# A two-layer encoder trunk on eight cores: five rearrangements at the seams, and softmax weights transposed by transfers instead of by TensorE

## The chip, the cores and the metric

One Trainium2 chip, 8 cores. Each core computes one batch element of 8 on its own, with its own copy of the weights; nothing passes between cores. The time is device microseconds of the slowest core, and the profile shown is that of the slowest core (core 5) of one execution.

## What is computed

Per batch element: 4096 positions of width 1024, and 256 memory tokens. In the order of the work:

- Layer 0 (`L0`): RMSNorm, one input projection (1024 to 2048), a gated spatial mix on 128-position blocks on one half of it and a causal convolution of 31 taps with LayerNorm and swish on the other, output projection, residual.
- Layer 1 (`L1`): RMSNorm, projection to 512, a complex state-space scan over the positions (32 groups of 16 channels, 64 states each), GELU, projection to 2048 with a sigmoid gate, residual.
- After each layer: cross attention of 4 heads into the memory (`C0`, `C1`), and a SwiGLU feed-forward of hidden width 2816 (`F0`, `F1`). At the end RMSNorm (`FN`).

```
x = x + mix(rmsnorm(x))
x = x + cross_attention(rmsnorm(x), rmsnorm(mem), wq, wk, wv, wo)
x = x + (silu(xn @ w_gate) * (xn @ w_up)) @ w_down
```

## The kernel before, in words

The work goes in passes over 8 tiles of 512 positions: `L0`, `C0`, `F0`, the odd layer, `C1`, `F1`. The residual stream x lives in DRAM as f32 (2 MB per tile) and comes in and goes out in four transfers of 512 KB; five SBUF slots (xA to xE) hold tiles, and `slot` (line 48) says which tile of which pass sits where. Matmuls are bf16 with 512 columns, f32 sums in the 8 PSUM banks, which are taken in turn (`Banks`, `open`, line 682). Every engine runs an order written out by hand: `tensor` (737) for TensorE, `scalar` (1125) for ScalarE, `vector` (1455) for VectorE, `gpsimd` (493) for GpSimd with all weight loads (f32 in DRAM, cast to bf16 on the way), `sync` (328) for the SyncE queue with x in and out and the small shuffles. Semaphores tie them; an engine waits in its own order.

Places that matter here:

- Start. GpSimd builds four blocks of the convolution matrix (line 499 and 500) and then issues the first weight loads (503). SyncE reorders the convolution's input and output between partitions by 16 transfers of 32 KB each, SBUF to SBUF (`shuffle`, 309; `unshuffle`, 316). VectorE computes the tables of the state-space layer (`turn`, 1593; `dve_last_turn`, 1703) and the normed memory (`dve_memory`, 1511) between its parts of tiles 0 and 1 (`dve_even`, 1744).
- Folding. During tiles 2 to 7 of `L0`, wk and wq, and wv and wo, are multiplied into the memory (16 folds, `FOLDS`, 43), so that attention needs only two products per tile: the scores, xn times `cm`, and the output, `cvw` times the transposed weights `cpt`.
- The turn from `L0` to `C0`. Tile 0 of `C0` is loaded into xC, whose place is used by the folds until the last one is done; its norm comes between the last output projections and the last convolution. Then follow the scores of tile 0 and the norm of tile 1.
- Attention (`pe_cross`, 954; `pe_ahead`, 946). For tile u: TensorE transposes the weights (`pe_turn`, 930: 4 blocks of 128 positions, each 8 transposes of 128x128 by the identity), makes the scores of tile u+1 (64 matmuls), then the output of tile u (`cvo`, 64 matmuls). ScalarE copies the transposed weights from PSUM to `cpt` (`act_turn`, 1321), takes the exponentials of tile u+1 (`act_exp`, 1310) and the squares of the tile after it. VectorE takes maxima, and writes the weights `cp` (`dve_weights`, 1797); that of a block may only write when the block's transposes of the tile before are done.
- The tables of the state-space layer are made on VectorE between the tiles of `C0` (`dve_tables`, 1542), in `zt` and `w2t`, which GpSimd clears first (542, 550). Transposed by TensorE and copied by ScalarE they go to DRAM from `w1ra` and `w1rb`.
- The first feed-forward's weights `wgu` come in 11 pieces (`load_gu`, 675). Pieces 4 and 5 lie where `w1rb` is, and wait until that is stored.
- Odd layer (`sync_odd`, 452): SyncE reorders GELU's output `gys` to `gy` by 16 transfers per tile, sends u, loads the normed x (`xl`) and, from tile 4 on, the x of `C1`.
- The end. After the last down projection: residual add, squares (ScalarE), their running sum (GpSimd, `pool_presum`, 711), one matmul, rstd, 8 scalings, the store.

## Time and profile before

| | us |
|---|---|
| median of 3 runs | 3283.64 |
| runs | 3281.16, 3283.64, 3525.70 |
| the profiled execution, slowest core by its own time | 3281.64 |
| its span in the profile (core 5) | 3280.0 |
| spans of the 8 cores | 3258.1 to 3280.0 |
| TensorE busy (matmuls) | 3122.4, 95% of the span |
| VectorE, ScalarE, GpSimd busy | 1389.0, 1155.1, 415.2 |

How to read it: an engine's busy time is the union of its instructions, and matmuls overlap, so the start of the next says more than the end of one. Idle time of an engine off the chain costs nothing. In a row of the timeline the last bracket is the engine's idle time before the row, and what was inferred to end it; a wait on several things can carry the name of the wrong one.

### The profile page before, as it was taken

Reading aid. Unit: us, or ns where it says so; the run is one execution under the profiler, and the core shown is the slowest. Engines: PE = TensorE matmul, PEld = TensorE weight load, DVE = VectorE, ACT = ScalarE, POOL = GpSimd, SP = SyncE. Lnnn points to the kernel's source line nnn. Section 1 sums busy time; section 2 is a strip of 40 time slices with the busy share of each in tenths; the row PEclk is TensorE's granted clock in tenths of the full one; section 3 lists DMA queues with packets and bytes.
Section 4 is the critical chain, followed back from the end, with each engine's and each line's share of the span. In section 5 each row is a group of like instructions: output and inputs, shape, how many; then the busy total and the mean of one; then the engine's idle time right before and its main releaser. Section 6 shows DMA issues by size and latency. Waiting matters only on the chain.

```text
span 3280.0 us, 49450 instructions; the slowest of 8 cores (3258.1 to 3280.0 us)
## 1 busy us (share of the span) xinstructions
PE 3122.4 (95%) x17213; PEld 1515.9 (46%) x17213; DVE 1389.0 (42%) x2373; ACT 1155.1 (35%) x2257; POOL 415.2 (13%) x429
## 2 busy tenths in 40 slices
PE   6799998899999999999999897899999999999998
PEld 3455565344444444444444554344444444444443
DVE  7644444788322223223223986566322223223222
ACT  4465555454313213222321333555213122222311
POOL 2111110100112012111210110000001011100100
PEclk9899999999999999999999998999999999999999
DMA  8577776533971021201114667585701001101100
GB/s 181 145 173 168 179 194 199 148 120 134 222 131 52 26 65 39 65 26 52 52 42 154 149 140 174 99 217 167 188 12 52 32 21 52 52 1 52 52 26 26
DMA packets 115167, 334.32 MB, mean 102 GB/s; under 512 B 33856, under 2 KB 46400, under 8 KB 107760
## 3 DMA queue, kind: packets, MB, share of 16 engines
q1 hardware_dynamic: 93456, 228.53, 21.6%
q0 software_dynamic: 21472, 102.64, 17.3%
q8 instruction: 146, 2.39, 0.3%
q14 instruction: 93, 0.76, 0.1%
HBM read 250.59 MB, written 125.63 MB: 115 GB/s over the span
## 4 chain that ended last, share of the span: by engine, by line
PE 81%; DVE 7%; DMA 4%; ACT 3%; issue 3%; SPq 2%; POOL 0%; DVEq 0%; ACTq 0%; POOLq 0%
PE ps L730 75%; SPq L319 2%; PE ps L878 2%; DMA scr_w<-w1rb 1%; ACT sq L1105 1%; DMA gy<-gys 1%; DVE xn L1443 1%; PE ps L787 1%; PE ps L703 1%; DMA l_wi<-l_w_in 1%; PE ps L937 1%; DVE cst L1794 1%; DVE cp0a L1805 0%; PE ps L804 0%; DVE rotp L1580 0%
## 5 line engine op out<-in xcount | busy, mean ns | idle before, releaser
L730 PE MATMUL ps<-xn,wgu 128*128 128x512 bf16 x5632 | 1227.1, 380 | 8.1 <-DMA wgu<-ffn_gu 5.0
L730 PEld LDWEIGHTS ps<-xn,wgu 128*128 128x128 bf16 x5632 | 551.6, 98 | 677.6 <-issue 16.0
L1842 DVE TENSOR_TENSOR hid<-scr,ps 128x512 bf16<-128x512 f32 x352 | 241.9, 687 | 915.5 <-PE ps L730 601.1
L730 PE MATMUL ps<-hid,wdn 128*128 128x512 bf16 x2816 | 610.7, 379 | 0.0
L1363 ACT ACTIVATE scr<-ps 128x512 f32<-128x512 f32 x352 | 210.2, 597 | 1041.9 <-PE ps L730 1041.5
L730 PEld LDWEIGHTS ps<-hid,wdn 128*128 128x128 bf16 x2816 | 275.4, 98 | 331.8
L1452 DVE TENSOR_TENSOR xB<-xB,ps 128x512 f32<-128x512 f32 x168 | 113.5, 686 | 367.5 <-PE ps L730 365.5
L730 PE MATMUL ps<-cm,xn 128*128 128x512 bf16 x1024 | 231.0, 383 | 8.6 <-DVE xn L1443 5.4
L730 PE MATMUL ps<-cpt,cvw 128*128 128x512 bf16 x1024 | 229.3, 383 | 7.5 <-ACT cpt L1331 7.5
L730 PE MATMUL ps<-xn,l_wi 128*128 128x512 bf16 x832 | 189.5, 387 | 21.3 <-DVE scr L1786 13.5
L722 POOL TENSOR_TENSOR rstd<-sq 128x512 f32<-128x512 bf16 x29 | 33.4, 1152 | 1190.6 <-ACT sq L1105 1157.3
L722 POOL TENSOR_TENSOR rstd<-rstd,sq 128x512 f32<-128x512 f32 x145 | 167.3, 1154 | 123.5 <-ACT sq L1105 115.5
L1452 DVE TENSOR_TENSOR xA<-xA,ps 128x512 f32<-128x512 f32 x104 | 70.3, 686 | 231.2 <-PE ps L730 230.8
L730 PEld LDWEIGHTS ps<-cm,xn 128*128 128x128 bf16 x1024 | 100.2, 99 | 132.2 <-issue 19.7
L730 PEld LDWEIGHTS ps<-cpt,cvw 128*128 128x128 bf16 x1024 | 100.1, 99 | 130.5 <-issue 14.4
L1105 ACT ACTIVATE sq<-xA 128x512 bf16<-128x512 f32 x232 | 130.2, 622 | 68.8 <-PE ps L703 40.5
L1318 ACT ACTIVATE ce<-ps,cst 128x256 f32<-128x256 f32 x256 | 118.5, 473 | 84.4 <-DVE cst L1794 68.0
L1363 ACT ACT_TABLE_LOAD x30 | 38.5, 1283 | 286.6 <-PE ps L730 284.2
L730 PEld LDWEIGHTS ps<-xn,l_wi 128*128 128x128 bf16 x832 | 82.9, 100 | 119.8 <-issue 29.9
L730 PE MATMUL ps<-gy,l_wo 128*128 128x512 bf16 x512 | 120.6, 397 | 13.6 <-DMA gy<-gys 6.4
L703 PE MATMUL ps<-sq,ones_bf 128*128 128x512 bf16 x216 | 74.3, 402 | 58.3 <-ACT sq L1105 41.8
L1443 DVE SCALAR_TENSOR_TENSOR xn<-xA,gv,rstd 128x512 bf16<-128x512 f32 x168 | 113.1, 746 | 21.8 <-ACT rstd L1123 21.6
(270 smaller groups left out, 2853.0 us busy)
## 6 DMA issues: line engine op xcount, KB each, us to landing
scr_res<-xB SPq DMA_DIRECT2D x68, 512.0 KB, 5.9
xA<-scr_res SPq DMA_DIRECT2D x52, 512.0 KB, 6.9
xB<-scr_res SPq DMA_DIRECT2D x52, 512.0 KB, 7.1
wgu<-ffn_gu POOLq DMA_DIRECT2D x22, 1024.0 KB, 15.1
scr_res<-xA SPq DMA_DIRECT2D x36, 512.0 KB, 2.8
xA<-x SPq DMA_DIRECT2D x32, 512.0 KB, 12.9
xB<-x SPq DMA_DIRECT2D x32, 512.0 KB, 10.2
scr_res<-xC POOLq DMA_DIRECT2D x32, 512.0 KB, 7.7
```

The costliest lines, as they stand in the source:

```text
L319: sp.dma_start(out=dst[32 * j:32 * j + 32, ph], in_=src[32 * ph:32 * ph + 32, 4 * j:4 * j + 4, :]).then_inc(sg.up(key, 16), 16)
L703: pe.matmul(pb, self.ones_bf[:], self.sq[:, dc % 4, :], start=dc == 0, stop=dc == 7).then_inc(P.up(("sqr",) + key + (dc,)))
L722: g.tensor_tensor(o, self.sq[:, 0, :] if dc == 1 else acc, self.sq[:, dc % 4, :], ALU.add).then_inc(G.up(("pre",) + key + (dc,)))
L730: i = pe.matmul(pb, lhs(k), rhs(k), start=k == 0, stop=k == n - 1)
L787: k = pe.matmul(pb[:, j * 256:j * 256 + 256], self.fp[:, dc, j * 128:j * 128 + 128], self.memn[n // 8][:, dc, :], start=dc == 0, stop=dc == 7)
L878: n = pe.matmul(pb[:, j * 128:(j + 1) * 128], self.conv[:, b, m].rearrange("p s c -> p (s c)"), hs[:, b, 32 - 4 * m:160 - 4 * m], start=m ...
L1105: a.activation(self.sq[:, dc % 4, :], self.x[s][:, dc, :], AF.Square).then_inc(A.up(("sq",) + key + (dc,)))
L1318: a.activation(ce[:, b % 2, k * 256:(k + 1) * 256], pb[:, h * 256:(h + 1) * 256], AF.Exp, bias=self.cst[:, 0, b % 2, k:k + 1], accum_out=s ...
L1363: a.activation(self.scr[:, hc % 2, :], self.bank_of(("ga", li, u, hc)), AF.Silu).then_inc(A.up(("ev", "ga", li, u, hc)))
L1443: v.scalar_tensor_tensor(self.xn[:, dc, :], self.x[s][:, dc, :], self.gv[:, gc + dc:gc + dc + 1], self.rstd[:], ALU.mult, ALU.mult).then_i ...
L1452: v.tensor_tensor(x, x, self.bank_of(key), ALU.add).then_inc(V.up(("x", ps, i, dc)))
L1842: v.tensor_tensor(self.hid[:, hc, :], self.scr[:, hc % 2, :], self.bank_of(("up", li, u, hc)), ALU.mult).then_inc(V.up(("hid", li, u, hc)))
```

## The change

1. Start: GpSimd builds two blocks before the weight loads and one after them; VectorE builds the other 13. The 16 transfers of the first shuffle and of the first unshuffle are split in two halves, one issued by SyncE and one by GpSimd. The mask product `gw` is made earlier. VectorE's turns of the tables and the normed memory move from tile 0 to tile 1: the memory to the place where the last turn was, turns 4, 8 and 16 around the statistics, the last turn between the residual adds. The first fold moves from place "a" to "b" of tile 2, and one goes to "b" of tile 7.
2. Slots: `C0`'s tile 0 goes to xA and tile 1 to xC. The sums of squares of tile 1 move behind the scores of tile 0. `cm` and `cvw` are loaded apart.
3. `zt` and `w2t` are cleared by transfers that read a small zeroed tile 16 times, instead of by GpSimd's memsets.
4. Loads: `w1rb` moves by 4 KB, so that piece 4 of `wgu` waits for `w2t`'s store only; order now 3, 4, 6, 5, 7, 8. The 8 transfers of `kab` go behind the down weights. In the odd layer `xl` 6 and 7 get places of their own, and x of `C1`'s tile 0 is loaded at tile 3 instead of 4. TensorE, ScalarE and VectorE do the first hidden chunk of `F0`'s tile 0 ahead of the output of `C0`'s last tile.
5. The last tile's down projections run in two halves of 256 positions (352 matmuls of 256 columns for 176 of 512). Residual, squares and sums of the first half are done during the second; the squares are summed by 8 matmuls of 256 columns per half instead of by GpSimd. Scalings and stores are per half (8 stores of half the size).
6. Softmax weights: `pe_turn` is gone. ScalarE's queue issues one transposing transfer per block, from `cp` (128x1024 bf16, 256 KB) straight to `cpt`; 64 in all, in the same place of ScalarE's order. `cvo` and VectorE's next write of `cp` wait for the landing.

The core of the diff:

```diff
-FOLDS = {2: ("a", "b", "c"), 3: ("a", "b", "c"), 4: ("a", "b", "c"), 5: ("a", "b", "c"), 6: ("a", "b", "c"), 7: ("a",)}
+FOLDS = {2: ("b", "c"), 3: ("a", "b", "c"), 4: ("a", "b", "c"), 5: ("a", "b", "c"), 6: ("a", "b", "c"), 7: ("a", "b")}
...
-        return (2, 0, 4, 1, 2, 0, 1, 2)[i]
+        return (0, 2, 4, 1, 2, 0, 1, 2)[i]
...
-                  at("xl2", [128, 8, T], BF16, 170)]
-            self.xl = [xl[k] for k in (0, 1, 2, 0, 1, 2, 0, 3)]
+                  at("xl2", [128, 8, T], BF16, 170), at("xl3", [128, 8, T], BF16, 178)]
+            self.xl = [xl[k] for k in (0, 1, 2, 0, 1, 2, 3, 4)]
...
-            self.w1r = [at("w1ra", [128, 4, 8, 128], BF16, 24), at("w1rb", [128, 4, 8, 128], BF16, 36)]
+            self.w1r = [at("w1ra", [128, 4, 8, 128], BF16, 24), at("w1rb", [128, 4, 8, 128], BF16, 40)]
...
-                    self.load_x(sp, "C0", 1, ("L0", i))
+                    self.load_x(sp, "C0", 0, ("L0", i))
...
-                self.unshuffle(sp, self.bs, self.bsh, self.bs_in, i - 1)
+                self.unshuffle(sp, self.bs, self.bsh, self.bs_in, i - 1, (0, 1) if i == 1 else LOW)
...
-                self.shuffle(sp, self.hsh[:].rearrange("p b n t -> p b (n t)")[:, :, 32:160], self.hb, self.hsh_in, i)
+                self.shuffle(sp, self.hsh[:].rearrange("p b n t -> p b (n t)")[:, :, 32:160], self.hb, self.hsh_in, i, (0, 1) if i == 0 else LOW)
...
-                    self.load_x(sp, "C0", 0, None)
+                    self.load_x(sp, "C0", 1, None)
...
+                    self.store_x(sp, "L0", 0)
                     sp.wait_ge(V.s, V["rotp"])
                     sp.dma_start(out=self.rot_d, in_=self.rotp[:]).then_inc(self.rot_out.up("all", 16), 16)
-                    self.store_x(sp, "L0", 0)
...
-                self.load_x(sp, "C0", u + 4, ("C0", u))
+                self.load_x(sp, "C0", 5 - u, ("C0", u))
...
+        s = slot("F1", NT - 1)
+        for h in range(2):
+            for c in range(4):
+                sp.wait_ge(V.s, V["finl", h, 2 * c + 1])
+                sp.dma_start(out=self.out_d[NT - 1][:, 2 * c:2 * c + 2, self.half(h)],
+                             in_=self.x[s][:, 2 * c:2 * c + 2, self.half(h)]).then_inc(self.xst[s][c].up(("F1", NT - 1), 16), 16)
...
-            if i == 1:
-                sp.wait_ge(P.s, P["u", 3, 3])
+            if i == 2:
+                for c in range(4):
+                    sp.wait_ge(self.lst[1][c].s, self.lst[1][c]["F0", NT - 1])
                 self.load_xl(sp, 6)
-            if i == 2:
                 self.load_xl(sp, 7)
-            if i == 4:
-                sp.wait_ge(P.s, P["u", 6, 3])
+            if i == 3:
+                sp.wait_ge(P.s, P["u", 4, 3])
                 self.load_x(sp, "C1", 0, None)
...
-        for b in range(4):
+        for b in range(2):
             g.tensor_tensor(*self.taps(b)).then_inc(G.up(("conv", b)))
         g.wait_ge(self.xin[0][3].s, self.xin[0][3]["L0", 0])
         for fc in range(4):
             g.dma_start(out=self.glu_w[:, fc], in_=d["l0_w_glu"][:, fc]).then_inc(self.glu_in[fc].up("all", 16), 16)
+        g.tensor_tensor(*self.taps(2)).then_inc(G.up(("conv", 2)))
         for seg in (2, 3):
             g.dma_start(out=self.l0_wi[:, seg], in_=d["l0_w_in"][:, seg - 2]).then_inc(self.wi_in[seg].up("all", 16), 16)
+        g.wait_ge(V.s, V["hg", 0, 3])
+        g.wait_ge(G.s, G["halo0"])
+        self.shuffle(g, self.hsh[:].rearrange("p b n t -> p b (n t)")[:, :, 32:160], self.hb, self.hshb_in, 0, (2, 3))
...
-            if i == 1:
-                g.wait_ge(self.rot_out.s, self.rot_out["all"])
-                self.load_fp(g, 0)
-                self.load_fq(g, 0)
...
+            if i == 1:
+                g.wait_ge(self.rot_out.s, self.rot_out["all"])
+                self.load_fp(g, 0)
+                self.load_fq(g, 0)
...
+        g.wait_ge(A.s, A["ev", "kv", len(FOLD_AT) - 1])
+        g.wait_ge(P.s, P["fa", len(FOLD_AT) - 1])
+        g.memset(self.zeros[:], 0.0).then_inc(G.up("zeros"))
+        clear = self.zeros[:].unsqueeze(1).to_broadcast([128, 16, 512])
         g.wait_ge(P.s, P["eo", NT - 1, 7])
-        g.memset(self.zt[:], 0.0).then_inc(G.up("zt0"))
-        g.memset(self.zeros[:], 0.0).then_inc(G.up("zeros"))
+        g.wait_ge(G.s, G["zeros"])
+        g.dma_start(out=self.zt[:].rearrange("p r q s c -> p (r q s c)").rearrange("p (k n) -> p k n", n=512), in_=clear).then_inc(self.zt_in.up("all", 16), 16)
...
+        g.dma_start(out=self.w2t[:].rearrange("p r q s c -> p (r q s c)").rearrange("p (k n) -> p k n", n=512), in_=clear).then_inc(self.w2t_in.up("all", 16), 16)
...
         g.wait_ge(self.w1r_out.s, self.w1r_out[0])
         self.load_gu(g, 0, 3)
+        g.wait_ge(self.w2_out.s, self.w2_out["all"])
+        self.load_gu(g, 0, 4)
         g.wait_ge(P.s, P["w1", 7])
         self.load_gu(g, 0, 6)
+        g.wait_ge(self.w1r_out.s, self.w1r_out[1])
+        self.load_gu(g, 0, 5)
         self.load_gu(g, 0, 7)
...
         self.load_gu(g, 0, 8)
-        g.wait_ge(self.w1r_out.s, self.w1r_out[1])
-        self.load_gu(g, 0, 4)
-        self.load_gu(g, 0, 5)
...
+        self.pe_sums(pe, ("C0", 1), range(4))
         self.pe_lnsums(pe, NT - 1)
-        for b in range(1, 4):
+        self.pe_scores(pe, 0, 0, 1)
+        self.pe_sums(pe, ("C0", 1), range(4, 8))
+        for b in range(2, 4):
             self.pe_scores(pe, 0, 0, b)
...
-            if i == NT - 1 and k == 1:
-                self.pe_sums(pe, ("C0", 1), range(8))
...
-        P, V = self.P, self.V
-        cp = self.ca[li][3][b // 2]
-        pb = self.open(pe, ("t", li, u, b), "a").bitcast(BF16)
-        pe.wait_ge(V.s, V["p", li, u, b])
-        for hm in range(8):
-            i = pe.transpose(pb[:, hm * 128:(hm + 1) * 128], cp[:, b % 2, hm * 128:(hm + 1) * 128], self.ident_bf[:])
-        i.then_inc(P.up(("t", li, u, b)))
...
-        pe.wait_ge(A.s, A["ev", "t", li, u, 3])
+        if (li, u) == (0, NT - 1):
+            self.pe_gate_hc(pe, 0, 0, 0)
+        for b in range(4):
+            pe.wait_ge(self.cpt_in[b].s, self.cpt_in[b][li, u])
...
+    def pe_last(self, pe):
+
+        P, V, A = self.P, self.V, self.A
+        wdn = self.ffn[1][1]
+        u = NT - 1
+        for h in range(2):
+            sl = self.half(h)
+            for dc in range(8):
+                pb = self.open(pe, ("dl", h, dc), "v")
+                for hc in range(HC):
+                    if (h, dc) == (0, 0):
+                        pe.wait_ge(V.s, V["hid", 1, u, hc])
+                    n = pe.matmul(pb[:, 0:T // 2], wdn[:, dc, hc, :], self.hid[:, hc, sl], start=hc == 0, stop=hc == HC - 1)
+                n.then_inc(P.up(("dl", h, dc)))
+                if (h, dc) == (1, 1):
+                    self.pe_last_sums(pe, 0)
+        self.pe_last_sums(pe, 1)
...
+        self.act_squares(a, ("C0", 1), range(4))
         self.act_exp(a, 0, 0, 0)
         self.act_lnr(a, NT - 1)
-        for b in range(1, 4):
+        self.act_squares(a, ("C0", 1), range(4, 8))
+        self.act_exp(a, 0, 0, 1)
+        self.act_rstd(a, ("C0", 1))
+        for b in range(2, 4):
...
-        if i == NT - 1:
-            self.act_squares(a, ("C0", 1), range(8))
         self.act_kv(a, i, "c")
...
-        if i == NT - 1:
-            self.act_rstd(a, ("C0", 1))
         self.act_fold(a, i, "c")
...
-        P, A = self.P, self.A
-        cpt = self.ca[li][4]
-        a.wait_ge(P.s, P["t", li, u, b])
+        P, V = self.P, self.V
+        cp, cpt = self.ca[li][3][b // 2], self.ca[li][4]
+        a.wait_ge(V.s, V["p", li, u, b])
         if (li, u, b) == (0, 0, 0):
-            a.wait_ge(self.V.s, self.V["ga", NT - 1, 3])
+            a.wait_ge(V.s, V["ga", NT - 1, 3])
         elif (li, u, b) == (1, 0, 0):
             a.wait_ge(P.s, P["y", NT - 1, 3])
         elif u > 0 and b == 0:
             a.wait_ge(P.s, P["cvo", li, u - 1, 7])
-        a.activation(cpt[:, :, b * 128:(b + 1) * 128], self.bank_of(("t", li, u, b)).bitcast(BF16).rearrange("p (h n) -> p h n", h=8),
-                     AF.Copy).then_inc(A.up(("ev", "t", li, u, b)))
+        a.dma_start_transpose(out=cpt[:, :, b * 128:(b + 1) * 128], in_=cp[:, b % 2, :]).then_inc(self.cpt_in[b].up((li, u), 16), 16)
 
     def act_cross(self, a, li, u):
...
-            for b in range(4 + 3 * fc, 7 + 3 * fc):
+        for fc in range(5):
+            for b in ((3, 4, 5), (6, 7), (8, 9), (10, 11), (12, 13, 14, 15))[fc]:
                 v.tensor_tensor(*self.taps(b)).then_inc(V.up(("conv", b)))
-            self.dve_hg(v, 0, fc)
+            if fc < 4:
+                self.dve_hg(v, 0, fc)
+        v.wait_ge(self.gate_in.s, self.gate_in["all"])
...
-                for k in range(6):
-                    self.dve_last_turn(v, k)
+                self.dve_memory(v)
             for fc in range(1, 4):
                 self.dve_hg(v, i, fc)
...
+            for n in (4, 8):
+                self.turn(v, self.rotq(0), self.rotq(1), n)
...
-            self.turn(v, self.rotq(0), self.rotq(1), 2)
+        if i == 1:
+            self.turn(v, self.rotq(0), self.rotq(1), 16)
         if i > 0:
...
+                if i == 1:
+                    self.dve_last_turn(v, dc)
...
-            for n in (4, 8, 16):
-                self.turn(v, self.rotq(0), self.rotq(1), n)
-            self.dve_memory(v)
+            self.turn(v, self.rotq(0), self.rotq(1), 2)
...
-            v.wait_ge(P.s, P["t", li, u - 1, b])
+            v.wait_ge(self.cpt_in[b].s, self.cpt_in[b][li, u - 1])
```

## Rows read from the trace of the kernel before

**Rows 1.** The page, parts 1 and 2: busy time, and granted clock in tenths.
```profile
PE 3122.4 (95%) x17213; PEld 1515.9 (46%) x17213; DVE 1389.0 (42%) x2373; ACT 1155.1 (35%) x2257; POOL 415.2 (13%) x429
...
PEclk9899999999999999999999998999999999999999
```
**Rows 2.** Timeline of TensorE, 20 to 120: start, length, row, [idle before, who ended it].
```profile
22.93 16.21 PE L730 MATMUL ps<-xn,l_wi 128*128 128x512 bf16 x64 [7.01 <-DMA l_wi<-l_w_glu]
...
61.31 5.94 PE L878 MATMUL ps<-hsh,conv 128*128 128x128 bf16 x72 [4.29 <-DVE s5c L1588]
...
92.62 12.05 PE L730 MATMUL ps<-xn,l_wi 128*128 128x512 bf16 x48 [13.49 <-DVE scr L1786]
...
114.25 6.05 PE L730 MATMUL ps<-l_wi,xn 128*128 128x512 bf16 x15 [6.12 <-DVE hb L1722]
```
**Rows 3.** Timeline of VectorE, 60 to 100.
```profile
67.29 5.38 DVE L1443 SCALAR_TENSOR_TENSOR xn<-xA,gv,rstd 128x512 bf16<-128x512 f32 x8
...
88.63 3.25 DVE L1517 SCALAR_TENSOR_TENSOR memp<-memT,gv,mrs 128x256 bf16<-128x256 f32 x8
91.80 0.68 DVE L1786 TENSOR_TENSOR scr<-ps,gb 128x512 f32<-128x512 f32 x1
```
**Rows 4.** Window at the turn from L0 to C0: window, length, busy as in rows 6.
```profile
540.00:560.00 20.00, 12.01 (x91) 7.32 (x88) 7.81 (x14) 8.82 (x16) 1.05 (x2) 0.74 0.98 297
```
**Rows 5.** Timeline of all engines, one tile of C1, 2165 to 2183.
```profile
2165.31 1.06 PE L937 MATMUL ps<-ident_bf,cp1a 128*128 128x128 bf16 x16
2166.07 3.77 ACT L1331 ACTIVATE cpt<-ps 128x1024 bf16<-128x1024 bf16 x4 [9.40 <-PE ps L937]
...
2167.10 13.98 PE L730 MATMUL ps<-cm,xn 128*128 128x512 bf16 x64
...
2169.88 0.47 ACT L1318 ACTIVATE ce<-ps,cst 128x256 f32<-128x256 f32 x1
...
2182.25 3.61 PE L730 MATMUL ps<-cpt,cvw 128*128 128x512 bf16 x16
```
**Rows 6.** Windows of three tiles: busy PE, PEld, DVE, ACT, POOL; clock, DMA share, GB/s.
```profile
731.00:765.00 34.00, 33.41 (x169) 15.40 (x168) 27.82 (x52) 17.43 (x48) 0.00 (x0) 0.96 0.35 124
...
840.00:860.00 20.00, 15.34 (x116) 8.66 (x115) 9.06 (x14) 8.58 (x10) 6.79 (x11) 0.92 0.86 184
2119.00:2150.00 31.00, 30.62 (x164) 14.62 (x164) 19.26 (x39) 14.60 (x36) 1.11 (x2) 1.00 0.91 204
```
**Rows 7.** Issue of SyncE's reordering transfers, and their time to landing (ns; us).
```profile
L319 SPq DMA_DIRECT2D gy<-gys x128: 507/577/1578, 1831.4 to 2089.8; - x128
...
DMA to landing us min/median/max: 1.8/2.7/21.8
```
**Rows 8.** Issue of plain 512 KB loads by SyncE.
```profile
L299 SPq DMA_DIRECT2D xA<-scr_res x52: 319/321/1027, 487.5 to 2965.4; - x52
```
**Rows 9.** Timeline of TensorE at the ends of C0 and C1 and in F0.
```profile
858.26 16.67 PE L730 MATMUL ps<-cpt,cvw 128*128 128x512 bf16 x64 [4.66 <-ACT cpt L1331]
...
907.53 12.70 PE L730 MATMUL ps<-xn,wgu 128*128 128x512 bf16 x49 [4.97 <-DMA wgu<-ffn_gu]
...
2326.05 13.97 PE L730 MATMUL ps<-cpt,cvw 128*128 128x512 bf16 x64 [2.83 <-ACT cpt L1331]
```
**Rows 10.** Window near the odd layer's end, columns as in rows 6.
```profile
1990.00:2017.00 27.00, 11.32 (x138) 7.93 (x139) 15.99 (x24) 7.57 (x12) 0.00 (x0) 0.62 0.99 259
```
**Rows 11.** Chain of waits, 1983 to 2033.
```profile
1983.60 0.51 SPq L319
...
1994.68 21.78 DMA gy<-gys
```
**Rows 12.** Timeline of the last 16 us.
```profile
3264.58 0.69 DVE L1452 TENSOR_TENSOR xB<-xB,ps 128x512 f32<-128x512 f32 x1 [4.06 <-PE ps L730]
...
3267.65 0.58 PE L709 MATMUL ps<-sq,ones_bf 128*128 128x512 bf16 x1 [3.18 <-POOL sq L722]
...
3271.18 5.39 DVE L1860 SCALAR_TENSOR_TENSOR xB<-xB,gv,rstd 128x512 f32<-128x512 f32 x8 [5.92 <-ACT rstd L1123]
```

More of the change, by code:

```diff
@@ L425, in sync @@
                 self.load_x(sp, "F1", u - 6, ("C1", u))
-        for u in range(NT):
+        for u in range(NT - 1):
             self.store_x(sp, "F1", u)
@@ L580, in gpsimd @@
             self.load_dn(g, 0, k)
+        g.wait_ge(self.kt_out.s, self.kt_out["all"])
+        for ab in range(2):
+            for ph in range(4):
+                n = 3 + 4 * ab - ph
+                g.dma_start(out=self.kab_d[32 * ph:32 * ph + 32, ab], in_=self.kt_d[:, :, n:n + 4, :]).then_inc(self.kab_out.up("all", 16), 16)
         L = self.l1_in
@@ L946, in pe_ahead @@
     def pe_ahead(self, pe, li, u):
-        for b in range(4):
-            self.pe_turn(pe, li, u, b)
         if u + 1 < NT:
@@ L989, in pe_gate_up, with pe_gate_hc @@
                 self.pe_presum(pe, nxt)
+    def pe_gate_hc(self, pe, li, u, hc):
+        wgu = self.ffn[li][0]
+        if u == 0 and hc % 2 == 0:
+            pe.wait_ge(self.gu_in[hc // 2].s, self.gu_in[hc // 2][li])
+        for k, nm, rd in ((0, "ga", "a"), (1, "up", "v")):
+            first = self.xn_ready(pe, ("F%d" % li, u)) if (hc, k) == (0, 0) else None
+            self.group(pe, (nm, li, u, hc), rd, lambda dc: wgu[:, hc, k, dc, :], lambda dc: self.xn[:, dc, :], 8, first=first)
     def pe_down(self, pe, li, u, dc, among=ALL):
@@ L997, in pe_down, with half, pe_last_sums @@
         self.group(pe, ("dn", li, u, dc), "v", lambda hc: wdn[:, dc, hc, :], lambda hc: self.hid[:, hc, :], HC, among, first=first)
+    def half(self, h):
+        return slice(h * (T // 2), (h + 1) * (T // 2))
+    def pe_last(self, pe):
[4 more added lines that the diff above has]
+            sl = self.half(h)
+            for dc in range(8):
+                pb = self.open(pe, ("dl", h, dc), "v")
[7 more added lines that the diff above has]
+        self.pe_last_sums(pe, 1)
+    def pe_last_sums(self, pe, h):
+        P, A = self.P, self.A
+        pb = self.open(pe, ("rms", "last", h), "a")
+        for dc in range(8):
+            pe.wait_ge(A.s, A["sql", h, dc])
+            pe.matmul(pb[:, 0:T // 2], self.ones_bf[:], self.sq[:, dc % 4, self.half(h)], start=dc == 0, stop=dc == 7).then_inc(P.up(("sums", h, dc)))
     def pe_odd(self, pe):
```

145 lines of the change are left out of this document (97 added, 48 removed).

## The prediction

> **What bounds the kernel now.** I read the page first, then TensorE's timeline for its gaps, then the windows and the chain of waits around each gap. TensorE is busy 3122.4 of 3280.0 us, at the full granted clock (2.4 GHz) nearly everywhere [rows 1]: it is the bound, and the other engines matter only where they let it stand. The gaps of its timeline add up to 135 us. Most lie at the seams: the first 115 us (32 us of waits, of which the four of [rows 2] are the largest), the turn from L0 to C0 [rows 4], the end of C0 and the start of F0 [rows 9], the end of the odd layer [rows 10, 11], the last 15.5 us [rows 12]. Inside the attention passes there is hardly a gap; what the change takes away there is work: 32 transposes per tile, which push the scores back from 2165.31 to 2167.10, so 1.79 us a tile [rows 5]. All sums are made against the profiled execution, 3281.6 us, which is 2 us under the median of 3283.64, so the forecast needs no shift that matters.
>
> **1. Start.** (a) The first weights end a wait of 7.01 us. Two blocks of taps fewer stand before their issue, about 3 us, but then x of tile 0 is the last condition: -2.5 us. (b) The first shuffle is 16 issues of 0.58 us on one queue, 9 us [rows 7]; two queues halve it, and it feeds the convolution that waits 4.29 us [rows 2]: -2. (c) In tile 0 VectorE ends the norm at 72.67 and starts the gate only at 91.80; between lie turns and the memory's norm [rows 3], and TensorE waits 13.49 us for it. Of these 19 us only one turn stays (3 us), so the gate starts when TensorE has its product, near 79, and the wait goes to about 1 us: -12. (d) The next wait, 6.12 us for `hb`, has the last turn (4.8 us) in front; the memory's 6.5 us takes that place: +1.7. What is late next is that same wait, which grows as TensorE comes earlier; and the unshuffle of tile 0 must wait for the memory's store, some 20 us before its use, with half the issues on each queue. Of the turns that move into tile 1, 8 us stand before the statistics and 5 between residual adds that TensorE paces; both have the average and output projections beside them. I take -14 for all of it, between -6 (the unshuffle late) and -17.
>
> **2. The turn.** In 20 us TensorE is busy 12.01 at a granted clock of 0.74 [rows 4]: it waits for x of C0's tile 0, whose place the folds hold. xA is free at tile 7, so this wait goes. x of tile 1 now comes late instead, but it is wanted only behind the scores of tile 0. Its squares and rstd (6 us of ScalarE) now lie between the exponentials, where ScalarE stood idle 3 to 4 us per block; the norm of tile 1, on which the next scores wait, can come some 2 us later. -9 + 2 = -7, between -10 and 0. The 1.79 us of transposes of this tile lay in the wait for that norm and give nothing.
>
> **3. Cleared tables.** The memsets were beside other work, and the transfers that replace them have 2 MB each to write while the DMA share is 0.35 to 0.6 [rows 6]. If one came late, VectorE's tables would wait, and C0's VectorE is busy 27.8 of 34 us a tile. 0, between -2 and +4.
>
> **4. Loads.** TensorE waits 4.97 us for a piece of `wgu`, and the 49 matmuls behind take 12.70 instead of 10.6 us [rows 9]. Piece 4 no longer waits for `w1rb`'s store, piece 5 is needed 7 us later: -7, between -9 and +3 (pieces 7 and 8 and the down weights now come behind the store). In the odd layer TensorE is busy 11.32 of 27 us at a clock of 0.62, while x of C1's tile 0, x of tile 1 and 2 MB of `cm` share queues that are full (0.99) [rows 10]. With x of tile 0 fetched a tile earlier the sums do not wait, but the chain ends in the landing of `gy`: 11 us of issues and then 21.78 us [rows 11], against a usual 2.7 [rows 7]. 2 of about 8 MB leave this stretch, so that landing shortens by a quarter or more: -8, between -16 and 0.
>
> **5. The tail.** From 3264.58 to 3280 stand one add, a square, GpSimd's add, a matmul, ScalarE's table load and rstd, 8 scalings in 5.4 us, and the store [rows 12]. For a half the scalings are 3 us, the last pieces half as long, GpSimd's add is gone: about 9 us in place of 15.5. 352 matmuls of 256 columns cost as much as 176 of 512 where weights load beside them; the 16 small sums cost 1 us. -6.5 + 0.5 = -6, between -2 and -8.
>
> **6. The transposing transfers.** The gain: 1.79 us of TensorE for 13 tiles (not tile 0 of C0, nor the two last tiles, where the wait is exposed). In C0 VectorE is busy 27.8 of 34 us [rows 6], its chain of maxima and weights is close to the bound, so I count half for six tiles: -23.3 + 5.4 = -18.
> The cost: the trace has no such transfer. What stands behind it: on ScalarE's queue the exponentials of the next tile (first at 2169.88, so 4.6 us after the output of the tile before; the copy took 3.77 us there already), then the squares that the sums wait for. On TensorE, `cvo` may start at 2182.25 - 1.79, so the last landing has 15.2 us from 2165.31 [rows 5]. VectorE's weights of block 0 wait for the landing of block 0, 8 us on. Issue bounds: below, a plain transfer, 0.32 us [rows 8]; above, eight reordering transfers of 32 KB for the same 256 KB, 8 x 0.577 = 4.6 us [rows 7]. Per tile that is 1.3 to 18.4 us. I take 2 us a block, 8 us a tile, nearer to the one instruction that it is; then the exponentials start 3.4 us later than now and catch up, since they need 1.8 us a block while the scores give one in 3.45. Landing: 2.7 us after issue as the reordering transfers, 11 us in all, under 15.2. But their maximum was 21.8, and the first C1 tiles run at a DMA share of 0.91 [rows 6, 7]: 2 us a tile for five tiles, +10. At the two ends nothing covers the landing. Before, the outputs waited 4.66 and 2.83 us after 1.79 of transposes [rows 9]; after, 11 us, of which C0's end has 3.45 us of the first hidden chunk beside it, with ScalarE still copying `w1rb` in front: +5 each, +10. Together -18 + 10 + 10 = +2, between -25 and far above.
> The Trainium skill, page "Advanced Engine Details and Errata", section X-Bar Transpose (TRN2), says that transposing transfers are as fast as regular ones, at 350 to 400 GB/s. By that, an estimate, the 1 MB of a tile takes 3 us and this term would be -10; no run here shows it yet.
>
> **The sum.** -14 - 7 + 0 - 7 - 8 - 6 + 2 = -40: 3281.6 - 40 = 3241 us.
>
> **The rivals.**
> A. Everything hides: the transposing transfers stall nothing and the seams give their bounds. -17 - 10 - 9 - 12 - 8 - 20 = -76, so 3206. For it: rows 5 leave 15.2 us. Against: VectorE in C0, full queues in C1.
> B. Landings are late in both passes. 4 us a tile for 13 tiles beyond my stalls, +50: 3291, no change. It speaks for it that SBUF-to-SBUF transfers already had landings of 21.8 us beside big loads [rows 7], and that 16 MB more go through the queues. Against: C0's queues are a third to a half busy.
> C. Slower: ScalarE's queue pays the upper bound. 18.4 us of issues a tile put the first exponentials 14 us later; three blocks of 1.8 us and the squares of 2.2 follow, 26 us after the tile's start, and the sums that `cvo` stands behind want them at 15. Some 10 us a tile for 14 tiles, and no gain by transposes: -42 + 140 + 12 at the ends = +110: 3392. It turns the change into a loss from about 3.2 us a block on. For it: reordering transfers cost SyncE 0.58 us for only 32 KB [rows 7]. Against: a copy of 512 KB costs 0.32 [rows 8], so issue does not follow bytes.
> D. The transfer itself is slow: 128x128 blocks one after another, each with a transfer's smallest landing of 1.8 us [rows 7], 32 blocks and 58 us a tile. TensorE's round becomes 13.8 + 58 against 31.6: +40 for 14 tiles, 3281.6 - 42 + 560 = 3800. It would double the attention passes. The same skill, page "VectorE: DVE Perf Modes", section The three transpose paths, gives a transfer 1309 ns for a 128x128 block against 390 ns on TensorE. By that, an estimate, 32 blocks are 42 us and the time is about 3580.
>
> **How the numbers follow.** Forecast 0.42 (own range 3216 to 3262), A 0.15 (below 3216), B 0.20 (3262 to 3347), C 0.14 (3347 to 3450), D 0.09 (above). A measurement of this kernel tells about 2% from no change, so 3218 and 3349 are the bounds. Faster: A, 0.16 with the forecast's edge. Slower: C and D, 0.23. Same: 0.61. The range takes the forecast, B, most of A and half of C: 3202 to 3400; about 0.05 is left out below and 0.15 above.
>
> **What would show it.** ScalarE's queue should have 64 transfers of about 2 us of issue and 3 us to landing; over 3.2 us is C, landings that grow with the DMA share are B. TensorE's scores and `cvo` in C1 should follow each other with a round of 30 us for 31.6 before. The waits at 92.62, 545.98, 907.53 and 1992 should be gone, that at 114 come some 12 us earlier, and the time from the last down matmul to the end be 9 us. A round of C1 longer than 31.6 us would make the forecast wrong at the sixth part; a first tile that ends no earlier, at the first.

## The result, and the profile after

The changed kernel takes 3490.1 us (median of 4 runs, 3469.25 to 3989.1) against 3283.71 for the kernel before beside it: a ratio of 1.062, with a 95% interval of 1.0545 to 1.0695. The forecast was 3241 us, the range ended at 3400. Here and below a median is over all runs, while the ratios leave disturbed runs out, so a median can lie higher than its ratio.

The page of the changed kernel, its slowest core's span 3467.7 us: busy time, granted clock, queues, chain, and two groups with their idle time and who ended it.

```profile
PE 3098.9 (89%) x16639; PEld 1505.6 (43%) x16892; DVE 1387.9 (40%) x2390; ACT 1091.9 (31%) x2203; POOL 404.0 (12%) x437
...
PEclk9999999698799999999999998888899999999999
...
q1 hardware_dynamic: 93520, 228.00, 21.2%
...
q10 hardware_dynamic: 67584, 16.79, 5.1%
...
PE ps L758 68%; ACTq L1404 8%; SPq L324 2%; PE ps L910 1%; ACT ce L1391 1%; PE ps L1042 1%; PE ps L731 1%; DMA gy<-gys 1%; DVE cst L1898 1%; PE ps L819 1%; ACT sq L1161 1%; DVE cp0a L1909 0%; ACT bsh L1326 0%; DVE cp1a L1909 0%; DMA cpt<-cp1b 0%
...
L731 PE MATMUL ps<-sq,ones_bf 128*128 128x512 bf16 x199 | 72.0, 433 | 218.6 <-ACT sq L1161 205.3
```

TensorE has less work than before, 3098.9 for 3122.4 us [rows 1], and yet the span is 188 us longer: it waits. The clock falls in the two attention passes (slices 8, 10 and 11, and 25 to 29), where it was full but for slice 28. The chain points at the place: 8% of it is ScalarE's queue at line 1404, the transposing transfer. The sums of squares wait 205.3 us for ScalarE. q10 is the transfers' queue: 16.79 MB in 5.1% of the engines' span, against 228 MB in 21.2% for q1, so a third of the rate.

The transfers' line: instructions, issue in ns (min/median/max), first and last start, and the time to landing in us.

```profile
L1404 ACTq DMA_TRANSPOSE cpt<-cp1a x16: 1248/1954/10872, 2157.5 to 2493.8; - x16
L1404 ACTq DMA_TRANSPOSE cpt<-cp1b x16: 2776/6752/9965, 2166.1 to 2500.2; - x16
...
DMA to landing us min/median/max: 3.1/13.0/59.9
```

cp1a holds blocks 0 and 1 of a tile's weights, cp1b blocks 2 and 3; cp0a and cp0b are the same in the first pass. The timeline of a tile of the second pass, and of the second tile of the first one, picked rows:

```profile
2280.94 4.65 ACTq L1404 DMA_TRANSPOSE cpt<-cp1a  x2
2285.67 14.33 ACTq L1404 DMA_TRANSPOSE cpt<-cp1b  x2
...
2263.34 1.62 PE L731 MATMUL ps<-sq,ones_bf 128*128 128x512 bf16 x3 [23.58 <-ACT sq L1161]
...
2309.83 1.62 PE L731 MATMUL ps<-sq,ones_bf 128*128 128x512 bf16 x3 [15.16 <-ACT sq L1161]
...
2514.50 16.55 PE L758 MATMUL ps<-cpt,cvw 128*128 128x512 bf16 x63 [22.22 <-DMA cpt<-cp1b]
...
621.99 56.71 ACTq L1404 DMA_TRANSPOSE cpt<-cp0b  x2
...
689.22 1.62 PE L731 MATMUL ps<-sq,ones_bf 128*128 128x512 bf16 x3 [52.23 <-ACT sq L1161]
```

The first two issues of this tile take 2.3 us each, near the 2 us of the forecast. The third and fourth take 7 us each, and 28 us each beside the FFN's first weights. Behind them on ScalarE stand the exponentials and squares, and TensorE's sums (compare [rows 5]: it went from scores to `cvo` without a gap). A round is the time from one tile's sums of squares to the next one's. From 2263.34 to 2446.57 lie four rounds of the second pass, 45.8 us each for 31.6 before. The end of that pass waits 22.22 us for 2.83 [rows 9]. The window of these four rounds, columns as in [rows 6]:

```profile
2263.00:2447.00 184.00, 126.91 (x537) 54.53 (x545) 83.93 (x180) 53.12 (x171) 2.65 (x5) 0.83 0.76 149
```

Two things in it matter later. TensorE is busy as long as it was with its own transposes (126.43 us in four rounds at a clock of 1.00, shown with the last experiments), since after its waits it works at a granted clock of 0.83: the lower clock eats what the missing transposes gave. And the mean DMA share is 0.76, so over a whole round the DMA engines are not full.

The other parts can be seen too: the gap at 92.62 is gone, that of 114.25 [rows 2] stands at 97.45, and the turn [rows 4] is full, up to the scores of tile 1, which still wait for that tile's norm.

```profile
97.45 6.40 PE L758 MATMUL ps<-l_wi,xn 128*128 128x512 bf16 x16 [7.21 <-DVE hb L1826]
```
```profile
530.00:550.00 20.00, 19.89 (x194) 13.80 (x194) 15.88 (x29) 16.14 (x46) 4.75 (x6) 1.00 1.00 317
```
```profile
561.86 19.19 PE L758 MATMUL ps<-cm,xn 128*128 128x512 bf16 x64 [7.51 <-DVE xn L1522]
```

### The profile page after: what moved, and what is told of

It is laid out like the page before. It is cut to its first block, busy times and chain, and to the rows that moved or that the text cites. A ratio compares the mean times of both kernels' runs of the same rounds, so it can differ in the third digit from the quotient of the medians.

```text
span 3467.7 us, 48548 instructions; the slowest of 8 cores (3428.1 to 3467.7 us)
## 1 busy us (share of the span) xinstructions
PE 3098.9 (89%) x16639; PEld 1505.6 (43%) x16892; DVE 1387.9 (40%) x2390; ACT 1091.9 (31%) x2203; POOL 404.0 (12%) x437
## 3 DMA queue, kind: packets, MB, share of 16 engines
q1 hardware_dynamic: 93520, 228.00, 21.2%
q10 hardware_dynamic: 67584, 16.79, 5.1%
## 4 chain that ended last, share of the span: by engine, by line
PE 74%; ACTq 8%; DVE 6%; ACT 4%; issue 3%; SPq 3%; DMA 2%; DVEq 0%; POOL 0%; POOLq 0%
PE ps L758 68%; ACTq L1404 8%; SPq L324 2%; PE ps L910 1%; ACT ce L1391 1%; PE ps L1042 1%; PE ps L731 1%; DMA gy<-gys 1%; DVE cst L1898 1%; PE ps L819 1%; ACT sq L1161 1%; DVE cp0a L1909 0%; ACT bsh L1326 0%; DVE cp1a L1909 0%; DMA cpt<-cp1b 0%
## 5 line engine op out<-in xcount | busy, mean ns | idle before, releaser
L758 PE MATMUL ps<-hid,wdn 128*128 128x512 bf16 x2586 | 569.4, 379 | 2.8
L758 PEld LDWEIGHTS ps<-hid,wdn 128*128 128x128 bf16 x2640 | 258.2, 98 | 311.0
L758 PE MATMUL ps<-cpt,cvw 128*128 128x512 bf16 x1007 | 245.9, 404 | 45.8 <-DMA cpt<-cp1b 22.2
L731 PE MATMUL ps<-sq,ones_bf 128*128 128x512 bf16 x199 | 72.0, 433 | 218.6 <-ACT sq L1161 205.3
L758 PE MATMUL ps<-cm,xn 128*128 128x512 bf16 x1024 | 237.8, 390 | 21.8 <-DVE xn L1522 17.6
L758 PE MATMUL ps<-xn,l_wi 128*128 128x512 bf16 x811 | 182.0, 381 | 7.3 <-DMA l_wi<-l_w_glu 5.3
L731 PEld LDWEIGHTS ps<-sq,ones_bf 128*128 128x128 bf16 x216 | 21.5, 99 | 267.0 <-issue 255.8
```

What stands on the lines that cost most here:

```text
L731: pe.matmul(pb, self.ones_bf[:], self.sq[:, dc % 4, :], start=dc == 0, stop=dc == 7).then_inc(P.up(("sqr",) + key + (dc,)))
L758: i = pe.matmul(pb, lhs(k), rhs(k), start=k == 0, stop=k == n - 1)
```

## The experiments

**1 and 2. The two halves of the change.** In the first run the transposes are back on TensorE and all else is changed; in the second the kernel before has only the transfers.

```
- a.dma_start_transpose(out=cpt[:, :, block b], in_=cp[:, b % 2, :])
+ a.wait_ge(P.s, P["t", li, u, b])    # pe_turn is back in pe_ahead
+ a.activation(cpt[:, :, block b], bank, AF.Copy)
```

> The changed kernel with the transposes given back to TensorE (parts 1 to 5 of the change stay). Theory (the transposing transfers cost it all): the parts 1 to 5 are worth what was summed for them, -42 us, or -45 with the first wait as measured: 3236 to 3245 us. Rival (the seams cost too, by worse order of loads or of the turn): above 3284 us, and waits over 10 us left at the turn from L0 to C0 or in the odd layer.

> The kernel before with only part 6, the transposing transfers. Theory: the whole loss and what the other parts gained: 3490 - 3242 = 248 us on top of 3284, so 3500 to 3560. Rival (the transfers hurt only beside the new order of loads and the cleared tables' transfers): 3284 to 3400.

The first takes 3241.91 us (ratio 0.9875, 0.9855 to 0.9895), the second 3539.41 (1.0783, 1.0723 to 1.0842); the kernel before had 3287.56 beside them. So parts 1 to 5 give 1.25%, 41 us, and the transfers cost some 250: 3490.1 - 3241.9 = 248 in the one, 3539.4 - 3287.6 = 252 in the other. Against the first run's trace the changed kernel is 116.3 us late at the first `gy` issue of the odd layer (1914.0 for 1797.7) and 221.9 at the second FFN's first gate matmuls (2536.71 for 2314.86): each attention pass pays a half.

The timeline of the first run where its parts show: the start, C0's second tile, the ends of C0 and C1, the tail.

```profile
61.69 5.42 PE L911 MATMUL ps<-hsh,conv 128*128 128x128 bf16 x72 [3.57 <-DVE rotp L1820]
...
99.53 6.44 PE L759 MATMUL ps<-l_wi,xn 128*128 128x512 bf16 x16 [6.73 <-DVE hb L1845]
...
626.31 18.76 PE L759 MATMUL ps<-cm,xn 128*128 128x512 bf16 x64 [4.60 <-DVE xn L1541]
...
837.83 13.97 PE L759 MATMUL ps<-cpt,cvw 128*128 128x512 bf16 x64 [1.21 <-ACT cpt L1420]
...
2293.91 15.30 PE L759 MATMUL ps<-cpt,cvw 128*128 128x512 bf16 x64 [2.83 <-ACT cpt L1420]
...
3196.88 24.18 PE L1057 MATMUL ps<-hid,wdn 128*128 128x256 bf16 x220
...
3222.94 14.57 PE L1057 MATMUL ps<-hid,wdn 128*128 128x256 bf16 x132
...
3240.64 3.25 DVE L1600 SCALAR_TENSOR_TENSOR xB<-xB,gv,rstd 128x256 f32<-128x256 f32 x8 [2.61 <-ACT rstd L1241]
```

**3. Without the FFN's weights beside the second pass.**

```
+ g.wait_ge(P.s, P["cvo", 1, NT - 1, 7])
  (loads of the second FFN's gate and up weights)
```

> The changed kernel, with the 22 MB of gate and up weights of the second feed-forward loaded only after C1, so that C1 has x in and out as its only other traffic; F1 then starts with a wait of its own, so only C1's rows count. If other traffic holds the transfers up: the four issues of a C1 tile take 8 to 9 us as in the quiet tiles of C0, and the round is 30 to 33 us. If the transposing transfer is slow by itself: the issues stay at 17 to 19 us and the round at 45 us.

One execution: 3538.17 us. From 2281.73 to 2459.23 four rounds take 44.4 us each, and a tile's four issues still 14 to 19 us. These weights are not the cause. x's stores and loads, 4 MB a tile, were still there. A tile's issues on ScalarE's and SyncE's queues; then the window of the four rounds, and the stretches of one tile before its issues and during them:

```profile
2300.57 4.74 ACTq L1405 DMA_TRANSPOSE cpt<-cp1a  x2
2305.40 9.47 ACTq L1405 DMA_TRANSPOSE cpt<-cp1b  x2
...
2302.61 8.20 SPq L304 DMA_DIRECT2D xB<-scr_res  x4
```
```profile
2281.73:2459.23 177.50, 128.91 (x544) 54.43 (x545) 83.11 (x177) 52.28 (x169) 0.00 (x0) 0.85 0.57 119
...
2289.00:2300.00 11.00, 11.00 (x53) 5.00 (x51) 7.68 (x12) 1.32 (x2) 0.00 (x0) 1.00 0.24 97
2300.00:2315.00 15.00, 14.31 (x67) 6.27 (x64) 4.14 (x7) 0.04 (x1) 0.00 (x0) 1.00 0.96 214
```

The mean DMA share is only 0.57, some 25 us of a round, and the transfers are as slow as ever. So time on the DMA engines is not short over a round. It is short at one point of it: the four transfers and the load of the next x (2 MB) are issued within 2 us of each other, and the share is 0.96 until the issues are through, for 0.24 in the 11 us before.

**4. Two blocks by transfer, two on TensorE.** The first run's kernel with transfers for blocks 0 and 1.

> As e1, but blocks 0 and 1 of each tile by transfer, blocks 2 and 3 by TensorE and ScalarE. If the queue takes two transfers at once and only the third and fourth wait: two issues take 4.7 us, the round in C1 is 31 to 32 us, and the time within 1% of e1. If each transfer costs by its own length: two issues take 9 us or more and the time is 60 to 130 us over e1.

3384.53 us (1.0301, 1.0277 to 1.0326), by the ratios 140 us over the first run: the rival's side, and above its range, though the issues are those of the theory. Three rounds (2207.96 to 2327.85) take 40.0 us each. In most tiles of the pass the two transfers hold ScalarE's queue for about 5 us, but landings come late (median 8.1 us), and VectorE, which may not overwrite `cp` before, waits for them:

```profile
2283.34 1.14 DVE L1928 TENSOR_SCALAR cp1a<-ce,cst 128x256 bf16<-128x256 f32 x4 [5.09 <-DMA cpt<-cp1a]
...
2286.87 2.14 PE L732 MATMUL ps<-sq,ones_bf 128*128 128x512 bf16 x4 [6.93 <-ACT sq L1176]
```

So the held queue is one way in which a slow transfer hurts, not the only one.

**5. Plain copies in the transfers' place.**

```
- a.dma_start_transpose(out=cpt[...], in_=cp[:, b % 2, :])
+ a.dma_start(out=cpt[...], in_=cp[:, b % 2, :] as (p h n))
```

> The changed kernel with each of the four transfers of a tile as a plain copy of the same 128x1024 block on the same queue, out in the same 128x8x128 pieces of 256 bytes, so that the weights reach the value sums untransposed (the output is not the reference's); waits, order and bytes stay. Theory (it is the transposition that makes the transfers slow, 95 GB/s in the profile of the changed kernel against 310 for the loads): a block takes about 1 us on the engines, four blocks are issued in 8 to 10 us and land within 4 us, and the kernel comes to 3230 to 3260 us, as with the transposes on TensorE. Rival (any transfer from SBUF to SBUF in 256-byte pieces, four a tile on ScalarE's queue beside x's traffic, is as slow): issues of 6 to 7 us for the third and fourth stay, and the time stays above 3420 us.

3366.61 us (1.0228, 1.0157 to 1.0299): neither. Half of the loss stays though nothing is transposed. The landing's median is 9.8 us and four rounds take 37.4 us each. Something other than transposing is shared by both. But transposing has a price too: beside the same traffic the copies lose 5.8 us a round and the transposing transfers 14.2.

**6. Third and fourth transfer behind two blocks of exponentials.**

```
  act_turn 0, 1; exponentials of blocks 0, 1
+ act_turn 2, 3
  exponentials of block 2; squares; exponentials of block 3
```

> The changed kernel with the third and fourth transfer of a tile issued behind the exponentials of the next tile's second block, and not ahead of the first; nothing else moves. Theory (half of the cost is that ScalarE's queue is held 18 us ahead of the exponentials, half is that the transfers land late): the first two issues take 4.6 us together as before, ScalarE's exponentials and squares come earlier, but the last block lands later than now; the tile round of the second cross pass stays at 42 to 48 us, the wait moves from the sums of squares to the value sums, and the time is 3440 to 3500 us. Rival (the whole cost is the held queue, and the landing has slack): the two later issues find the queue free and take 2.3 us each, the round falls to 34 us or less, and the time to below 3330 us.

1.0554 (1.048 to 1.0628), against 1.062 not told apart; 3467.37 us is its lowest run. The second pass's rounds fall to 39.1 us, more than the theory had, but not to the 34 of the rival. TensorE still waits for the squares, and VectorE 28.2 us in all for landings of `cp1a`, 68.6 for `cp0a`. The theory's halves are not proved by this. Its rival is out.

**7 and 8. The small parts.** The first run's kernel with GpSimd's memsets again; then, besides, the odd layer's loads as before.

```
- g.dma_start(out=self.zt as (p k n), in_=zeros, broadcast)
+ g.memset(self.zt[:], 0.0)           # w2t likewise
```

> The changed kernel with the transposes on TensorE (3241.9 us, 0.9875 of the kernel before) and the two zero tables cleared by GpSimd's own instruction again, not by a broadcasting transfer; one part undone. Theory (the clearing transfer lands 15.7 us after its issue and holds the first table step, from which VectorE and TensorE wait some 8 us at the seam between the first layer and the cross pass): 8 us less, a ratio of 0.983 to 0.987 to the kernel before (3232 to 3236 us). Rival (the seam's 8 us are of the order of the first tiles, and the clearing costs nothing, as predicted): no change from 0.9875, within 0.0008.

> As the run before it, and the odd layer's loads (tiles 6 and 7 of xl, x of the second cross pass) at their places in the kernel before, with its buffers. Theory (the moved loads gained nothing, a wait of 11.9 us for gy came in the place of those that went): within 2 us of the run before it, either way. Rival (the moved loads gain the 8 us that were predicted and another part loses them): 6 to 10 us slower than the run before it.

0.9921 (0.9893 to 0.9948) and 0.9929 (0.9902 to 0.9956). Both are worse than the first run's 0.9875, against the theory, but on this chip the runs of the kernel before that the ratios use lie between 3281 and 3310 us, so the times decide neither. The traces say more. In the first run's chain of waits stood the clearing transfer:

```profile
601.70 15.71 DMA zt<-zeros
```

With the memset the sums at 645.52 come at 637.03, 8.5 us earlier. Of these, 2.0 were there before the clearing matters (the first outputs start at 598.84 for 600.88); from those outputs to these sums the median over the eight cores is 44.5 us with the transfer and 38.3 with the memset, so 6.2 us. But a wait returns, and at the sixth tile 3.2 us are left with the head start (774.28 for 777.45), 1.1 without it:

```profile
706.29 2.14 PE L732 MATMUL ps<-sq,ones_bf 128*128 128x512 bf16 x4 [4.40 <-ACT sq L1176]
```

From the first outputs to the first `gy` issue of the odd layer the medians of the two runs differ by 0.7 us.

From the first to the last `gy` issue the odd layer takes 254.9 us in the seventh run, 260.0 in the eighth (at a clock of 0.975 for 0.986), 258.0 in the first and 258.4 before. Over all eight cores the median is 251.6 us before and 250.9 in the first run: no gain of 8 us. Whether 2 or 3 are gained stays open.

**9 to 11. The DMA engines freed in the second pass.** The weights held back as in the third run, and of x only 8 of 128 partitions stored and loaded in this pass (loads from its fourth tile on, with those of `F1`'s first two tiles that fall into it); with the transposing transfers, with TensorE's transposes, and with plain copies.

```
+ w = 8 if ps == "C1" else 128                    # stores
+ w = 8 if (ps == "C1" and i > 2) or (ps == "F1" and i < 2) else 128    # loads
  sp.dma_start(out=dst[0:w, ...], in_=self.x[s][0:w, ...])
```

> The changed kernel with the DMA engines freed in the second cross pass: the FFN weights that load beside it wait until it is over, and of x's stores and loads in this pass only 8 of 128 partitions are moved (the output is not the reference's); the four transfers of a tile stay. Read in the pass alone. Theory (transfers and x's 4 MB a tile together ask for more than the DMA engines have: share 0.71 with the transposes on TensorE, and some 11 us a tile on top): alone, the first block lands about 3 us after its issue, the four within 12 us, the four issues take 9 to 11 us, and a tile's round falls from 46 us to 32 to 35 us. Rival (a transfer is slow by itself, whatever runs beside it): third and fourth issue stay at 6 to 7 us each, the median landing at 10 us or more, and the round at 42 us or more.

> The same freed pass with the transposes on TensorE, as the mark to measure the other two against. Both theories: the pass is bound by TensorE already, so a tile's round stays at 31 to 32 us; if x's traffic delays the pass by itself, it is shorter by a microsecond or more.

> The same freed pass with plain copies of the same blocks on ScalarE's queue in the place of the transposing ones (the output is not the reference's). Theory (a plain copy costs the engines about half of a transposing one, 2.4 against 5.1% of their span in the two profiles; both wait for x's traffic): four issues in 3 to 6 us, landing within 5 us, round 31 to 33 us. Rival (pieces of 256 bytes from SBUF to SBUF are slow by themselves): median landing still near 10 us and a round of 38 us or more.

Each is read in one execution and in the pass alone; "freed pass" stands for it below. The ninth, a tile's issues, and its landings in the pass:

```profile
2284.99 3.30 ACTq L1407 DMA_TRANSPOSE cpt<-cp1a  x2
2288.38 3.41 ACTq L1407 DMA_TRANSPOSE cpt<-cp1b  x2
```
```profile
DMA to landing us min/median/max: 3.3/5.3/28.2
```
The three over four rounds each, windows as in [rows 6] (ninth, tenth, eleventh):

```profile
2301.00:2437.00 136.00, 126.03 (x545) 53.72 (x545) 83.35 (x178) 52.76 (x170) 0.00 (x0) 0.95 0.29 39
```
```profile
2113.00:2240.00 127.00, 126.38 (x675) 60.18 (x673) 82.67 (x178) 69.20 (x186) 0.00 (x0) 1.00 0.04 9
```
```profile
2178.00:2301.00 123.00, 119.09 (x537) 52.93 (x545) 83.68 (x178) 52.47 (x169) 0.00 (x0) 1.00 0.21 44
```

Four issues take 6.7 us in place of 19, and a round 33.9 in place of 45.8 us. With TensorE's transposes it is 31.7, as ever; with copies 30.7. The theory's times hold, against its rival: the transfer is not slow by itself, it is slow beside x's traffic. Of the 14.2 us a round that the change lost, 12 go with that traffic. The queue's share in the ninth run's window, and that of the changed kernel in its own (2263 to 2447):

```profile
q10 hardware_dynamic: 16896, 4.20, 24.6%
```
```profile
q10 hardware_dynamic: 16896, 4.20, 21.8%
```

24.6% of 136 us over four tiles are 8.4 us a tile of all 16 engines; 21.8% of 184 us are 10.0. And this is what the pass had free, in the first run:

```profile
2117.00:2244.00 127.00, 126.43 (x676) 60.16 (x674) 82.84 (x179) 69.14 (x186) 3.82 (x7) 1.00 0.74 196
```

0.74 of 31.75 us are 23.5, and with 8.4 it is 31.9: a DMA side as full as TensorE's. A forecast that had made this sum would have been warned. But the sum does not explain the 45.8 us, and it is not what decides: the third run asks for 25 us a round and loses nearly as much. The third run's stretches say more. The transposes start together with the load of the next x; by that run's own figures, an estimate, 2 MB of x at 272 GB/s (16.78 MB in 34.8% of its four rounds' 177.5 us) are 7.7 us and the four transposes (21.5%) 9.5, together 17 us, about what the four issues take (14 to 19). Behind them come the exponentials, the squares and TensorE's sums, one after another, while the DMA engines run empty again. That the load of x alone, moved away from the transposes, would free them is not shown: the freed pass takes loads and stores away together.

**12. The first pass's second tile.**

```
  (ahead of the first three pieces of the first FFN's weights)
+ for b in range(4):
+     g.wait_ge(self.cpt_in[b].s, self.cpt_in[b][0, 1])
```

> The changed kernel with one wait added on GpSimd: the first three pieces of the FFN's gate and up weights, issued at 619.65 us in its profile, wait until the four transfers of the first cross pass's second tile have landed. Theory (contention: the 56.71 us that the third and fourth issue of that tile take, and TensorE's wait of 52.23 us behind them, are the transfers queued behind those weights on the DMA engines): the two issues take 8 to 15 us, the wait falls to 5 to 18 us, and the kernel gains 25 to 47 us over the changed kernel: 3443 to 3465 us, a ratio of 1.048 to 1.055 to the kernel before; what is not gained back is paid by the next tile, beside which the weights now load. Rival (the transfers of the pass's first tiles are held by x's own stores and loads or by themselves): the issue stays above 40 us and the time within 10 us of 3490.

3441.3 us (1.0498, 1.043 to 1.0565), by the ratios 40 us less than the changed kernel, as expected (the medians differ by 49). The intervals of the two ratios just touch, so the traces have to carry it, and they do: TensorE's wait in that tile is 0.46 us for 52.23. The same contention is at work in the first pass. Where the changed kernel's window read

```profile
615.00:690.00 75.00, 18.13 (x66) 6.78 (x67) 19.77 (x37) 7.87 (x28) 1.61 (x3) 0.59 1.01 117
```

with all DMA engines taken and TensorE at work a quarter of the time, the tile's four issues now take 9.3 us, and the next tile, beside which the weights now load, pays a part, 28.5 us of issue and 24.82 of wait:

```profile
642.89 1.93 PE L733 MATMUL ps<-sq,ones_bf 128*128 128x512 bf16 x4 [0.46 <-ACT sq L1163]
...
618.29 3.44 ACTq L1406 DMA_TRANSPOSE cpt<-cp0a  x2
621.81 5.87 ACTq L1406 DMA_TRANSPOSE cpt<-cp0b  x2
659.91 14.02 ACTq L1406 DMA_TRANSPOSE cpt<-cp0a  x2
674.02 14.46 ACTq L1406 DMA_TRANSPOSE cpt<-cp0b  x2
...
698.47 2.14 PE L733 MATMUL ps<-sq,ones_bf 128*128 128x512 bf16 x4 [24.82 <-ACT sq L1163]
```

The version that beats both kernels is the first run's: all parts but the transfers, 3241.91 us.

## Why the prediction was wrong

**The step that failed** is the cost of the sixth part. It had three sizes, "2 us a block, 8 us a tile", "Landing: 2.7 us after issue", and "2 us a tile for five tiles, +10". Measured: 2.3 us a block for the first two and 7 for the others, 19 us a tile; a median landing of 13.0 us; 14.2 us lost a round in the four rounds read, more in the one before them. The term is some +250 us, not +2.

The 2 us were right for an issue into a queue that has room: 1.7 us a block in the freed pass. What I took as fixed depends on what else is under way on the DMA engines. The forecast priced issue by the number of instructions, and landing by another transfer's usual case; it never asked what else is issued in the same microseconds, the load of the next x, nor set the transfers' own time on the DMA engines against it. The share of 0.91 in [rows 6], which it quoted, would have been a warning, but not the reason: at 0.57 the third run lost as much.

The gain in that step was there: with copies in the freed pass, so without transposes on TensorE, a round is 30.7 for 31.7 us, so 1.0 us of the 1.79 taken [rows 5]. In the changed kernel the lower clock eats it.

**Rivals.** C named the right place and price: ScalarE's queue held 18.4 us a tile, exponentials and squares late, TensorE's sums behind them, a loss from 3.2 us a block on. It had 3392 us, since it gave 10 us a tile for 14 tiles; the second pass lost 14, and the first had single waits of 52.23 and 21.82 us. But its reason, an issue price that belongs to a reordering transfer, is not what the runs show. The reason is B's, big loads beside the transfers, and B's late landings are also what the fourth run shows by itself. C's place with B's cause is what happened; the forecast weighed them as separate, each against its own mild end. D is excluded: 6.7 us of issue and 5.3 to landing in the freed pass, not 58 us.

The Trainium skill, page "Advanced Engine Details and Errata", section X-Bar Transpose (TRN2), has transposing transfers at 350 to 400 GB/s. For these blocks, out in pieces of 256 bytes, the queue moved 4.20 MB in 33.5 us of the engines' time in the freed pass, 125 GB/s, and the measurement decides. The 1309 ns for a 128x128 block of its page "VectorE: DVE Perf Modes", section The three transpose paths, would be, an estimate, 42 us a tile; the runs show 8.4 us of engine time for these 32 blocks.

**1. Start: right in sum, by luck in its terms.** TensorE's restart behind the wait for `hb` went from 114.25 to 99.53 in the first run, -14.7 for -14. But the first two terms, (a) and (b), were to bring -4.5 ahead of the convolution, and it starts at 61.69 for 61.31 (over the eight cores' medians -1.3); the wait at 92.62 gave -14.2 for -12 instead (78.82), the matmuls behind it ran 1.5 us shorter, and the wait for `hb` grew by 0.6 for the 1.7 of (d). And not all of it lasts: at the last output projection of L0 the shift is -10.9 (529.24 for 540.10).

**2. Turn: right in kind, too small.** At the end of C0's first scores the shift is -22.1 (561.15 for 583.24), so the turn gave -11.2 for -7, beyond the -10 of its range. Together with the start it is -22 for -21.

**3. Cleared tables: missed at the seam.** Not 0 but +6 at the next seam, of which about 1 is left by the odd layer, inside the range. The transfer of zeros landed 15.7 us after its issue, VectorE stood for it 12.28 us, and TensorE behind that. "2 MB each to write" had been the thing to price, as in part 6.

**4. Loads: half.** The wait at 907.53 is gone and the shift grows by 10 for 7 us from C0's end to the odd layer. The odd layer gave 0 for 8: its last chain ends in a landing of 11.94 us in place of 21.78 [rows 11], as forecast, but earlier tiles wait for `gy` where they didn't (5.68 us at 1915.47). That the moved loads, which now lie beside these transfers, are the reason is likely but not shown.

**5. Tail: right** in its length: 9.6 us from the last down matmul's end to the end (about 3237.5 to 3247.1), for 9. The two halves cost more than the 0.5 us taken: from 3196.88 to 3237.5 they and their sums are 40.6 us, the 176 matmuls before were 38.2, so the part gave -3.5 for -6.

Parts 1 to 5, summed as -42, came to -41 by the ratio (34 to 48 by its interval). The terms missed by more than the sum, the turn by 4 one way, the odd layer by 8 the other, so the closeness is partly luck. The first run's profiled execution (3248.68 us, the longest of its four) shows only -33 between the spans, 3280.0 and 3247.1; the 7 us between it and the other three are not explained.

## What to carry to other kernels

Work that moves from a busy engine to transfers has two budgets: issue on the queue's engine, and time on the DMA engines. Add the new transfers' engine time to the share that the window shows; near the whole round it is a warning (31.9 of 31.75 us here). But a low mean share is no all-clear, as the third run shows (0.57). Ask which other transfers start at the same point of the round, and sum those: landings and issues both stretch by them, and whatever stands behind the issue pays. A queue that holds computing instructions behind it (ScalarE's exponentials) is a bad place for transfers that can be backed up. It is not the only thing wrong here: with the queue held 5 us the fourth run still lost 140 us. No run put the transfers on another engine's queue, or x's load elsewhere in the round.

## What the runs showed of the hardware

An issue isn't a constant: the same transposing transfer held ScalarE's queue 1.25 us at best, 7 us behind two of its kind beside x's traffic, and 28 us beside 3 MB of weights. The engines need 8.4 us for a tile's four transposes of 128x1024 bf16, and for plain copies in the same 256-byte pieces some 5.2 us ((0.21 - 0.04) x 30.75), so 125 and some 200 GB/s, where x's plain traffic runs at 272 GB/s in the third run's pass. The DMA engines can be idle 43% of a pass (share 0.57) and a transfer in it still land three to four times later than its earliest, if it starts beside a 2 MB load (median 9.3 us for `cp1a` and 14.5 for `cp1b`, for 3.4 at best). A broadcast of zeros into a 2 MB table took 15.7 us, GpSimd's memset of it 6.92.
